# Three-pass products: from passes outermost to thirds of the tokens outermost

### What is the reference?

```python
def cross_attn(h, mk, mv, l, P):
    q = (h @ P['w_xq'][l]).reshape(B, L, H_X, DH_X)          # 1024 x 1024
    ...
    return o.reshape(B, L, D_MODEL) @ P['w_xo'][l]           # 1024 x 1024

def mlp(h, l, P):
    return jnp.square(jax.nn.relu(h @ P['w_up'][l])) @ P['w_down'][l]   # 1024 x 4096, 4096 x 1024

def trunk(x, ...):
    for l in range(DEPTH):                                    # 2 layers
        h = rmsnorm(x, P['norm_mix'][l])
        out = even_mixer(h, ...) if l % 2 == 0 else odd_mixer(h, ...)
        x = x + out
        x = x + cross_attn(rmsnorm(x, P['norm_x'][l]), mem_k[l], mem_v[l], l, P)
        x = x + mlp(rmsnorm(x, P['norm_f'][l]), l, P)
    y = rmsnorm(x, P['norm_out'])
```

### What does the change do?

The two inner loops change places, so the thirds are the outer one, and the low weights' pass comes second instead of third. The first start flag and the last stop flag of each bank stay with the first and the last pass.

```diff
             for k in chunks:
                 if wait_src is not None:
                     wait_src(pe, k)
-                for n_pass, (wt, src) in enumerate(((wh, hi), (wh, lo), (wl, hi))):
-                    for n in range(3):
+                for n in range(3):
+                    for n_pass, (wt, src) in enumerate(((wh, hi), (wl, hi), (wh, lo))):
                         ins = nc.tensor.matmul(ps[:, 3 * (j % 2) + n, 0:N3], wt[:, k, :],
                                                src[:, k, n * N3:(n + 1) * N3], start=(k == chunks[0] and n_pass == 0),
                                                stop=(k == chunks[-1] and n_pass == 2))
```

### Where does the old version spend its time?

The page is one execution under the profiler, slowest core; times in us unless marked ns, Lnnn a source line. Parts: engine busy times, 40 slices in busy tenths (PEclk is TensorE's granted clock), DMA queues, the critical chain, the costliest instruction groups (busy, mean ns, idle before and its releaser), DMA issues.

```text
span 3766.8 us, 55199 instructions
## 1 busy us (share of the span) xinstructions
PE 3602.3 (96%) x22697; PEld 3290.3 (87%) x22697; DVE 1459.1 (39%) x1537; ACT 718.8 (19%) x1065; POOL 1200.6 (32%) x662
## 2 busy tenths in 40 slices
PE   9988899899999989999999999999998999999997
PEld 7666667688898979999999999939996999999997
DVE  3055498634352064312121337945215521312133
ACT  3044323122211131201010112132122110101010
POOL 2011011323131304444444445603230444444442
PEclk9999999999899999999999999999999999999998
DMA  2000255643425232111111111361424111111111
GB/s 93 34 12 28 64 173 175 125 126 113 137 68 183 86 145 82 47 46 45 45 50 45 45 51 49 97 132 46 174 83 179 44 47 45 45 45 51 45 45 62
DMA packets 89905, 302.00 MB, mean 80 GB/s; under 512 B 11225, under 2 KB 12458, under 8 KB 83090
## 3 DMA queue, kind: packets, MB, share of 16 engines
q1 hardware_dynamic: 72498, 203.54, 17.2%
q0 software_dynamic: 17248, 96.12, 7.3%
HBM read 272.63 MB, written 28.03 MB: 80 GB/s over the span
## 4 chain that ended last, share of the span: by engine, by line
PE 83%; DVE 7%; issue 3%; ACT 3%; POOL 2%; DMA 2%; POOLq 0%; SPq 0%; DVEq 0%; ACTq 0%
PE ps L654 53%; PE ps L623 6%; PE ps L2359 2%; PE ps L638 2%; PE ps L728 2%; PE ps L1905 1%; PE ps L887 1%; PE ps L1530 1%; PE ps L1910 1%; PE ps L906 1%; PE ps L1521 1%; PE ps L1532 1%; PE ps L1486 1%; POOL w_hi L307 1%; DMA w_raw<-wallb 1%
## 5 line engine op out<-in xcount | busy, mean ns | idle before, releaser
L307 POOL TENSOR_TENSOR w_hi<-w_raw,ones 128x1024 fp32r<-128x1024 f32 x190 | 460.3, 2422 | 1268.3 <-PE ps L654 1149.2
L654 PE MATMUL ps<-h_hi,w_hi 128*128 128x344 f32 x2928 | 622.8, 321 | 6.4 <-POOL w_lo L308 3.7
L654 PE MATMUL ps<-h_lo,w_hi 128*128 128x344 f32 x2928 | 621.7, 321 | 0.0
L654 PE MATMUL ps<-h_hi,w_lo 128*128 128x344 f32 x2928 | 618.6, 320 | 0.0
L654 PEld LDWEIGHTS ps<-h_hi,w_hi 128*128 128x128 f32 x2928 | 492.9, 188 | 7.6 <-issue 7.6
L308 POOL TENSOR_TENSOR w_lo<-w_raw,w_hi 128x1024 fp32r<-128x1024 f32 x190 | 492.5, 2592 | 14.9
L654 PEld LDWEIGHTS ps<-h_lo,w_hi 128*128 128x128 f32 x2928 | 496.1, 189 | 0.0
L654 PEld LDWEIGHTS ps<-h_hi,w_lo 128*128 128x128 f32 x2928 | 488.1, 188 | 0.0
L654 PE MATMUL ps<-a_hi,w_hi 128*128 128x344 f32 x1536 | 326.2, 321 | 0.0
L654 PE MATMUL ps<-a_lo,w_hi 128*128 128x344 f32 x1536 | 325.9, 320 | 0.0
L654 PE MATMUL ps<-a_hi,w_lo 128*128 128x344 f32 x1536 | 324.3, 319 | 0.0
(11 more groups left out here) (508 smaller groups left out, 4376.4 us busy)
## 6 DMA issues: line engine op xcount, KB each, us to landing
w_raw<-wallb SPq DMA_DIRECT2D x224, 512.0 KB, 3.2
xT<-vpool SPq DMA_DIRECT2D x128, 256.0 KB, 2.9
xT<-kpool SPq DMA_DIRECT2D x64, 256.0 KB, 3.1
xT<-kpool POOLq DMA_DIRECT2D x64, 256.0 KB, 3.8
xT<-cmk POOLq DMA_DIRECT2D x16, 1024.0 KB, 5.1
la<-cmv POOLq DMA_DIRECT2D x14, 1024.0 KB, 7.3
w<-wall SPq DMA_DIRECT2D x13, 1024.0 KB, 6.3
x<-x_spill SPq DMA_DIRECT2D x48, 270.0 KB, 13.1
```

The lines of the kernel that those rows point to most:

```text
L307: S["pool"].link(nc.gpsimd.tensor_tensor(w_hi[:, s], w_raw[:, s], one, ALU.mult))
L654: ins = nc.tensor.matmul(ps[:, 3 * (j % 2) + n, 0:N3], wt[:, k, :], src[:, k, n * N3:(n + 1) * N3], start=(k == chunks[0] and n_pass == 0) ...
```

### What were the times without the change?

| | |
|---|---|
| median of 3 runs | 3778.67 us (3767.95 to 3781.65) |
| the profiled execution's own time | 3768.45 us |
| its span | 3766.8 us |
| granted TensorE clock, mean | 0.984 |
| busy share of the span | PE 96%, PEld 87%, DVE 39%, POOL 32%, ACT 19% |
| share of line 654 in the chain that ended last | 53% |
| matmuls in the trace | 22697 |

### What happened to the run time?

New time over old: 0.9947, so faster.

The changed kernel took 3755.47 us (median of 6 runs, 3752.03 to 3758.25), the kernel before, timed with it, 3780.16 us (6 runs, 3767.95 to 3787.75): ratio 0.9947, 95% interval 0.9932 to 0.9962. The profiled execution of the changed kernel took 3758.25 us, with a span of 3756.7 us.

What follows compares the result with a forecast made beforehand. TensorE was taken to bound the kernel where the change acts, so only matmul spacing counts. Half of an estimated 18 us bank gain (9024 x 2 ns), nothing for loads, gave 3770 us, range 3735 to 3800.

Steps and rivals of the forecast that it cites:

- Only the spacing of the matmuls can move the time: In the stretch of these products TensorE is busy throughout, one matmul per 157.5 ns; splitting, transfers and epilogues run in its shadow.
- No more weight loads, and none dearer: Each matmul already has its own weight load, 2928 beside 2928, 188 ns each; weights changing every matmul add none.
- What moves is the bank: Three consecutive matmuls of the 13,536 accumulate on one bank; 2 ns for 9024 gives 18 us less, half taken.
- The rival for slower, a wait on the bank just written: Accumulating on what the matmul before wrote waits: 5 ns in 9024 matmuls, 45 us, 3824 us; chance of slower 0.15.
- the two cases held likeliest: For the whole kernel's time: within 0.5%, chance 0.60, and faster, chance 0.25.

### Why the direction was right and the reason wrong

**Only the spacing of the matmuls can move the time: right.** Before and after the change, tiles (72 matmuls that fill one set of three banks) follow each other without a break in the MLP, and from start to start a matmul there takes 156.67 instead of 157.87 ns at a granted clock of 1.00. For the 13,536 matmuls of the three-pass products (188 tiles) that is 16.3 us of 3780, 0.43%.

**The main cause is the order in which the tokens are streamed.** With the token order alone put back in the changed kernel, a matmul took 157.87 ns again and the kernel 3770.51 us against 3771.67 us of the kernel before on the same chip (ratio 0.9995). With the bank order alone put back it kept 156.67 ns (ratio 0.9978), with the weight order alone put back too (ratio 0.9973).

**No more weight loads, and none dearer: right.** There is one load of 188 ns for each matmul before and after, and loading the same weights six times in a row or changing them made no difference to the spacing.

**"What moves is the bank": this step failed.** The prediction went through loads, columns, waits and banks and left out that the exchange of loops also changes which tokens TensorE reads next, high and low part of one third before the next third. It then took its estimate of gain, 2 ns for 9024 matmuls or 18 us, from two other products, 0.854 ns a column in one that goes round three banks and 0.848 in one that stays on one, and halved it. Holding one bank for three matmuls alone, with tokens and weights in the old order, gave 157.87 ns and 3771.82 us against 3771.67: nothing. That 18 us is near the 16.3 us of the trace is chance. The two products also differ in what they stream (tokens in one, weights in the other) and in its length (344 and 272 columns), so they couldn't tell the bank apart. And the difference between them went with the clock. The first product runs in two stretches of 384 matmuls in the trace before (length, PE busy and count of line 623, clock, DMA share, GB/s):

```profile
78.00:195.00 117.00, 111.42 (x384) 1.00 0.12 41
440.00:567.00 127.00, 114.30 (x384) 0.97 0.49 163
```

At a granted clock of 1.00 it takes 111.42/384 = 290.2 ns, 0.843 ns a column, no more than the product that stays on one bank.

**The rival for slower, a wait on the bank just written: rightly given little.** The prediction feared that a matmul that accumulates on what the one before has just written waits for it, and priced 5 ns of waiting at 45 us. Two thirds of the matmuls now do so, and with the bank order alone changed, either way, the spacing stayed where it was, at 157.87 and at 156.67 ns.

**The size.** The forecast was 3770 us, 8.7 us under the time then known; the tiles gave 16.3 us. In the first comparison the medians lie 24.7 us apart, 0.65%, and the ratio on record, 0.9947, is 0.53%, with an interval from 0.38% to 0.68%, across the bound of 0.5% between the two cases held likeliest. Later comparisons of kernels with the new token order gave 0.22% to 0.33%. The tiles of all these have the same 11,280 ns, so the scatter isn't theirs. It goes with the mean granted clock of a run: with the old pass sequence in the new token order, four runs at 0.980 took 3763.6 to 3767.0 us, and the three runs at 0.980 of the kernel before, beside them, 3780.0 to 3783.8 us, 16.5 us apart by their means.

This clock isn't the same for the two orders. On the chip where banks, weights and tokens were put back one at a time, the mean over the runs was 0.980 and 0.981 for the two kernels with the new token order and 0.983 for each of the three with the old one, and the new order was only 8.8 and 10.5 us ahead there. Part of it shows in the traces, in the stretch in which the MLP of the first layer ends (length, busy and counts of PE, PEld, DVE, ACT and POOL, clock, DMA share, GB/s; before, then after):

```profile
2200.00:2650.00 450.00, 437.80 (x2975) 372.38 (x2974) 279.35 (x261) 106.41 (x136) 179.52 (x77) 1.00 0.29 78
2200.00:2650.00 450.00, 439.90 (x2962) 369.05 (x2961) 280.32 (x263) 108.50 (x141) 176.76 (x76) 0.98 0.29 78
```

So some of what the spacing gains is given back in the clock. That the closer spacing is the cause wasn't tried: with all starts alike, at 157.78 ns, the same window shows 0.99. Why the medians of the first comparison lie 8.4 us further apart than the tiles account for stays open.

**What stays open.** The start offsets of the streamed tokens take part: with all offsets alike within 256 bytes, both orders took 157.78 ns, so of the two sets of places tried the new order gains only with thirds of 1376 bytes one behind the other. The distance between the thirds changed together with the offsets and wasn't tried alone. It isn't the number of jumps: nine matmuls in a row from one place took 157.31 ns, more than the new order's 156.67 with three places. By which rule a sequence of offsets makes a spacing wasn't found.

### What carries over to other kernels?

When loops round a matmul are exchanged, list all that changes from one matmul to the next, the streamed operand too and not only weights and banks, and put them back one at a time. In a stretch that TensorE fills, count matmuls per window or take tile periods from the starts: here they were good to 1 ns in 11,300, while single comparisons scattered between 0.2 and 0.5% for the same tile, in part because the granted clock differed. Going round three banks or staying on one, and keeping or changing the weights, are free choices at this size.

### What did the runs show of the hardware that was not expected?

A matmul of 344 columns, each behind its own weight load, didn't start at even distances but in a fixed pattern: over 34 tiles following each other the tile time was the same within 1 ns, each single spacing within 3 ns, and kernels with the same token order had the same pattern on two chips. The pattern depended on where the streamed tokens start: 151 to 172 ns with passes outermost, 152 to 161 ns with thirds outermost, repeating every 24 matmuls, which is eight steps of 1376 bytes or 43 x 256 bytes, and 156 to 159 ns with all starts alike within 256 bytes. Banks and weights changed no spacing by more than 1 ns and no tile time.

The Trainium skill, in TensorE: Matmul & The Clock Gate, section Back-to-back issue gap, gives N/2.4 + 2.5 ns for an isolated matmul's gap at full clock, by which an estimate for 344 columns is 145.8 ns, and says that for many columns this is more than a stream of loads and matmuls takes. The traces don't agree: 156.67 to 157.87 ns in a stream of matmuls with a load each, at a granted clock of 1.00, and the measurement decides.
